# Projection weights requested before a stage begins, cosine steps interleaved with token copies, and four context tiles requested before the latent stores

### What is the reference?

```python
def reference(...):
    cos, sin = axial_rope(x_sample.shape[1])
    xc, xs = x_prompt, x_sample
    for layer in range(DEPTH):                       # DEPTH = 2
        mod_c = modulation(c_ctx[None, :], w_mod[layer], b_mod[layer])
        mod_s = modulation(c, w_mod[layer], b_mod[layer])
        hc = adaln(xc, mod_c[0], mod_c[1])
        hs = adaln(xs, mod_s[0], mod_s[1])
        # even layer: z = h @ w_in_even, split into q, k, v, u, v_b; attention beside a gated MLP
        # odd layer:  z = h @ w_in_odd,  split into q, k, v; windowed attention (latent), dense (context)
        out_c, kc, vc = mixer(hc, w_in, ..., w_out)
        out_s, _, _ = mixer(hs, w_in, ..., w_out, rope=(cos, sin), ctx_kv=cache)
        xc = xc + mod_c[2] * out_c
        xs = xs + mod_s[2] * out_s
        xc = xc + mod_c[5] * conv_ffn(adaln(xc, mod_c[3], mod_c[4]), w_up, conv_w, conv_b, w_down)
        xs = xs + mod_s[5] * conv_ffn(adaln(xs, mod_s[3], mod_s[4]), w_up, conv_w, conv_b, w_down)
    return (xc, xs, new_k_attn, new_v_attn, new_k_swa, new_v_swa)
```

### What was edited?

Four things are done. The projection loads of a stage enter the list behind the loads of the stage before, and the last down block asks for three loads ahead instead of two, so that up to three of the next stage's entries are requested beside the last down blocks. The memset of ones in `VA` moves to the front of its stage, before the loads that are left. Of the ten vector steps of the cosine table nine are put between the copies of token tiles 0 to 8; the last stays where all ten were. Four buffers `xpt` on the memory of the rotary tables take the context tiles; the first four are requested behind the last latent barrier, ahead of the latent stores.

```diff
--- before.py
+++ after.py
@@ -223,15 +223,17 @@
         tb = [o.tile("m8", 4, (("a_lx" if h == 0 else "d_lx"), n)) for h in range(2)]
         o.add("loadx", n=n, grp=grp, t=t, tb=tb)
 
-    o.add("rope", dst="S", i=0)
+    o.add("rope", dst="S", i=0, part=None)
     for b in range(4):
         for t in range(3 * b, 3 * b + 3):
             loadx("S", t)
+            if t < 9:
+                o.add("rope", dst="C", i=1, part=t)
         mod(0, b, first_mods[b])
     o.add("modfin", L=0, j0=8, n=o.count["mod"] - 1)
     for t in range(12, 16):
         loadx("S", t)
-    o.add("rope", dst="C", i=1)
+    o.add("rope", dst="C", i=1, part=9)
     o.add("consts")
     o.add("bar", n=o.num("bar"))
 
@@ -362,6 +364,15 @@
             if next(active[0], "end") == "end":
                 active.pop(0)
 
+    def proj_loads(st):
+        st.lkv = o.load("col", st=st, c0=st.KOFF, w=st.WKV)
+        st.lu = o.load("col", st=st, c0=768, w=512) if st.even else None
+        st.lvb = o.load("col", st=st, c0=1280, w=512) if st.even else None
+        st.lq = [o.load("q", st=st, m=m) for m in range(st.NQC // 4)]
+        st.hold = None if st.even or not st.S else o.load("hold", st=st)
+
+    stages = [Stage(grp, L) for grp in ("S", "P") for L in range(2)]
+    proj_loads(stages[0])
     for grp in ("S", "P"):
         T = TS if grp == "S" else TP
         if grp == "P":
@@ -369,25 +380,23 @@
                 loadx(grp, t)
             o.add("bar", n=o.num("bar"))
         for L in range(2):
-            st = Stage(grp, L)
+            st = stages.pop(0)
             S = st.S
             o.add("begin", st=st)
             st.last, st.lastk, st.bias = {}, {}, {}
-            lkv = o.load("col", st=st, c0=st.KOFF, w=st.WKV)
-            lu = o.load("col", st=st, c0=768, w=512) if st.even else None
-            lvb = o.load("col", st=st, c0=1280, w=512) if st.even else None
-            lq = [o.load("q", st=st, m=m) for m in range(st.NQC // 4)]
-            st.hold = None if st.even or not S else o.load("hold", st=st)
+            lkv, lu, lvb, lq = st.lkv, st.lu, st.lvb, st.lq
             ml1 = [o.load("mod", L=l, blk=b) for l, b in latent_mods(st)]
             wout = [o.load("wout", st=st, cb=cb) for cb in range(2)]
             nsb = 2 if S else 1
             ffn = [{"u": [o.load("up", st=st, u=u) for u in range(FC // 2)], "d": [o.load("down", st=st, co=co) for co in range(KC)]} for _ in range(nsb)]
+            if stages:
+                proj_loads(stages[0])
+            o.add("vones", st=st)
             o.need(st.hold or lq[-1], ahead=0)
             st.ada0 = o.count.get("ada", 0)
             o.add("shift", st=st)
             for _ in ada(st, 0):
                 pass
-            o.add("vones", st=st)
             gens = []
             for blk in range(st.nblk):
                 part = []
@@ -598,7 +607,8 @@
                 o.add("fin", **late)
                 active = [a2(st, 1, pc, None) for pc in plans[sbi + 1][0]] if sbi + 1 < len(sblocks) else []
                 for co in range(KC):
-                    ld = o.need(ffn[sbi]["d"][co])
+                    last = stages and sbi + 1 == len(sblocks) and co == KC - 1
+                    ld = o.need(ffn[sbi]["d"][co], ahead=3 if last else 2)
                     for wi, (c0, N, at, ln) in enumerate(windows):
                         n = o.num("dn")
                         m, mf = o.tile("bank5", 5, ("d_dn", n))
@@ -608,6 +618,8 @@
                 while active:
                     step_gens(active, 1)
                 o.add("bar", n=o.num("bar"))
+        if grp == "S":
+            o.add("early", n=o.count["lx"])
         for t in range(T // 128):
             n = o.num("sx")
             tb = [o.tile("m8", 4, (("a_sx" if h == 0 else "d_sx"), n)) for h in range(2)]
@@ -717,6 +729,14 @@
 
 
     xst = [ar.alloc("xst", [128, 1024], F32) for _ in range(4)]
+    after_xst = ar.top
+    ar.top = rope_at
+    xpt = [ar.alloc("xpt", [128, 1024], F32) for _ in range(4)]
+    assert ar.top <= rope_end
+    ar.top = after_xst
+
+    def token_tile(s):
+        return (xst if s["grp"] == "S" else xpt)[s["t"] % 4]
 
 
     buf = {}
@@ -877,7 +897,7 @@
                         pe.wait_ge(sg[name], key)
                     for cc in range(4):
                         c = 4 * h + cc
-                        i = nc.tensor.transpose(bank(m % 4)[:, cc * 128:(cc + 1) * 128], xst[s["t"] % 4][:, c * 128:(c + 1) * 128], ident[:])
+                        i = nc.tensor.transpose(bank(m % 4)[:, cc * 128:(cc + 1) * 128], token_tile(s)[:, c * 128:(c + 1) * 128], ident[:])
                     i.then_inc(*sg["p_lx"].mark((s["n"], h)))
             elif k == "cache" and s["t"] < 4:
                 st = s["st"]
@@ -1064,7 +1084,7 @@
                 ac(out=tmp_s[:, 4:5], in_=tmp_s[:, 3:4], func=AF.Exp, scale=-LN_THETA / 16.0).then_inc(*sg["a_set"].mark("inv"))
                 act.wait_ge(sg["d_set"], ("t", CVEC))
                 ac(out=scT[:].rearrange("p c r -> p r c"), in_=cT[:].rearrange("p (r c) -> p r c", r=2), func=AF.Silu).then_inc(*sg["a_set"].mark("sc"))
-            elif k == "rope":
+            elif k == "rope" and s["part"] in (None, 9):
                 act.wait_ge(sg["d_rope"], (s["i"], "x"))
                 ac(out=(ropeS if s["dst"] == "S" else ropeC)[:], in_=tmp_h[:], func=AF.Sin).then_inc(*sg["a_rope"].mark(s["i"]))
             elif k == "consts":
@@ -1245,25 +1265,34 @@
                 d, i = sg["d_rope"], s["i"]
                 shift = 0.0 if s["dst"] == "S" else float(np.pi / 2)
                 dst = (ropeS if s["dst"] == "S" else ropeC)[:]
-                dve.wait_ge(sg["d_set"], "ang")
-                if i:
-                    dve.wait_ge(sg["a_rope"], i - 1)
-                tsc(out=tmp_h[:], in0=tmp_g[:], scalar1=shift, scalar2=1.0 / TWO_PI, op0=ALU.add, op1=ALU.mult).then_inc(*d.mark((i, 0)))
-                dve.wait_ge(d, (i, 0))
-                v.tensor_copy(out=tmp_i2[:], in_=tmp_h[:]).then_inc(*d.mark((i, 1)))
-                dve.wait_ge(d, (i, 1))
-                v.tensor_copy(out=tmp_h[:], in_=tmp_i2[:]).then_inc(*d.mark((i, 2)))
-                dve.wait_ge(d, (i, 2))
-                tsc(out=tmp_h[:], in0=tmp_h[:], scalar1=-TWO_PI, scalar2=shift, op0=ALU.mult, op1=ALU.add).then_inc(*d.mark((i, 3)))
-                dve.wait_ge(d, (i, 3))
-                tt(out=tmp_h[:], in0=tmp_h[:], in1=tmp_g[:], op=ALU.add).then_inc(*d.mark((i, 4)))
-                for j, sgn in enumerate((1.0, -1.0)):
-                    dve.wait_ge(d, (i, 4 + 2 * j))
-                    tsc(out=dst, in0=tmp_h[:], scalar1=sgn, scalar2=PI, op0=ALU.mult, op1=ALU.is_gt).then_inc(*d.mark((i, 5 + 2 * j)))
-                    dve.wait_ge(d, (i, 5 + 2 * j))
-                    stt(out=tmp_h[:], in0=dst, scalar=-sgn * TWO_PI, in1=tmp_h[:], op0=ALU.mult, op1=ALU.add).then_inc(*d.mark((i, 6 + 2 * j)))
-                dve.wait_ge(d, (i, 8))
-                tsc(out=tmp_h[:], in0=tmp_h[:], scalar1=PI, scalar2=-PI, op0=ALU.min, op1=ALU.max).then_inc(*d.mark((i, "x")))
+                for part in (range(10) if s["part"] is None else [s["part"]]):
+                    if part == 0:
+                        dve.wait_ge(sg["d_set"], "ang")
+                        if i:
+                            dve.wait_ge(sg["a_rope"], i - 1)
+                        tsc(out=tmp_h[:], in0=tmp_g[:], scalar1=shift, scalar2=1.0 / TWO_PI, op0=ALU.add, op1=ALU.mult).then_inc(*d.mark((i, 0)))
+                    elif part == 1:
+                        dve.wait_ge(d, (i, 0))
+                        v.tensor_copy(out=tmp_i2[:], in_=tmp_h[:]).then_inc(*d.mark((i, 1)))
+                    elif part == 2:
+                        dve.wait_ge(d, (i, 1))
+                        v.tensor_copy(out=tmp_h[:], in_=tmp_i2[:]).then_inc(*d.mark((i, 2)))
+                    elif part == 3:
+                        dve.wait_ge(d, (i, 2))
+                        tsc(out=tmp_h[:], in0=tmp_h[:], scalar1=-TWO_PI, scalar2=shift, op0=ALU.mult, op1=ALU.add).then_inc(*d.mark((i, 3)))
+                    elif part == 4:
+                        dve.wait_ge(d, (i, 3))
+                        tt(out=tmp_h[:], in0=tmp_h[:], in1=tmp_g[:], op=ALU.add).then_inc(*d.mark((i, 4)))
+                    elif part < 9:
+                        sgn = 1.0 if part < 7 else -1.0
+                        dve.wait_ge(d, (i, part - 1))
+                        if part % 2:
+                            tsc(out=dst, in0=tmp_h[:], scalar1=sgn, scalar2=PI, op0=ALU.mult, op1=ALU.is_gt).then_inc(*d.mark((i, part)))
+                        else:
+                            stt(out=tmp_h[:], in0=dst, scalar=-sgn * TWO_PI, in1=tmp_h[:], op0=ALU.mult, op1=ALU.add).then_inc(*d.mark((i, part)))
+                    else:
+                        dve.wait_ge(d, (i, 8))
+                        tsc(out=tmp_h[:], in0=tmp_h[:], scalar1=PI, scalar2=-PI, op0=ALU.min, op1=ALU.max).then_inc(*d.mark((i, "x")))
             elif k == "mod":
```

(7 more changed lines are left out.)

### What did one profiled run look like?

The page is one execution under the profiler, slowest core; times in us unless marked ns, Lnnn a source line. Parts: engine busy times, 40 slices in busy tenths (PEclk is TensorE's granted clock), DMA queues, the critical chain, the costliest instruction groups (busy, mean ns, idle before and its releaser), DMA issues.

```text
span 3084.5 us, 48947 instructions; the slowest of 8 cores (3062.2 to 3084.5 us)
## 1 busy us (share of the span) xinstructions
PE 2685.3 (87%) x15511; PEld 1451.0 (47%) x15677; DVE 1824.8 (59%) x3086; ACT 1695.1 (55%) x2345; POOL 866.2 (28%) x859
## 2 busy tenths in 40 slices
PE   3587999989999997889988999999676999667999
PEld 3343333336666663434434666666333444343444
DVE  5565222258947934768876973882345881455872
ACT  1365999926625613679973652660364650483540
POOL 1222000014424424453331551550101441201540
PEclk9798999999999998999999999999888999888999
DMA  8501532025675566012231666556912555613665
GB/s 165 68 2 24 85 46 39 1 28 69 74 84 66 69 67 55 1 30 40 40 55 17 75 75 76 72 62 73 199 33 34 77 65 57 67 30 42 78 71 92
DMA packets 383106, 185.21 MB, mean 60 GB/s; under 512 B 192184, under 2 KB 376456, under 8 KB 382856
## 3 DMA queue, kind: packets, MB, share of 16 engines
q0 software_dynamic: 365056, 151.01, 41.9%
q1 hardware_dynamic: 17800, 31.06, 3.0%
HBM read 317.31 MB, written 15.73 MB: 108 GB/s over the span
## 4 chain that ended last, share of the span: by engine, by line
PE 51%; DVE 18%; issue 13%; ACT 11%; DMA 4%; POOL 2%; SPq 1%; DVEq 1%; ACTq 0%; another core or an unknown queue 0%; POOLq 0%
PE psall L848 40%; DVE zt L1497 7%; ACT PT L1141 6%; PE psall L922 3%; PE psall L992 2%; PE psall L1010 2%; DVE rl L1426 2%; DVE rl L1442 2%; DMA xst<-xs 1%; DVE QA L1447 1%; PE psall L934 1%; DVE zt L1499 1%; DMA ring<-w_in_even 1%; PE psall L1028 1%; DMA ys<-xst 1%
## 5 line engine op out<-in xcount | busy, mean ns | idle before, releaser
L848 PE MATMUL psall<-h,ring 128*128 128x343 bf16 (+2 forms) x5604 | 923.8, 327 | 22.5 <-ACT h L1175 16.4
L848 PEld LDWEIGHTS psall<-h,ring 128*128 128x128 bf16 x5632 | 548.3, 97 | 398.9 <-issue 28.6
L1184 ACT ACTIVATE zt<-psall,cwT 128x342 f32<-128x342 f32 (+1 forms) x704 | 471.6, 670 | 390.1 <-PE psall L848 237.0
L1141 ACT ACTIVATE PT<-psall,negB 128x1536 bf16<-128x1536 f32 (+1 forms) x464 | 590.4, 1347 | 45.0 <-PE psall L992 36.2
L1617 POOL TENSOR_TENSOR actT<-zt,zt 128x342 bf16<-128x342 f32 (+1 forms) x352 | 353.2, 1003 | 486.1 <-ACT zt L1191 362.2
L1499 DVE SCALAR_TENSOR_TENSOR zt<-psall,cwT,zt 128x342 f32<-128x342 f32 (+1 forms) x704 | 434.9, 618 | 75.7 <-DVE zt L1497 3.2
L848 PE MATMUL psall<-actT,ring 128*128 128x341 bf16 (+2 forms) x2802 | 465.6, 327 | 12.1 <-POOL actT L1617 7.6
L1497 DVE SCALAR_TENSOR_TENSOR zt<-psall,cwT,zt 128x342 f32<-128x342 f32 (+1 forms) x704 | 430.6, 612 | 48.5 <-ACT zt L1184 42.4
L848 PEld LDWEIGHTS psall<-actT,ring 128*128 128x128 bf16 x2816 | 274.6, 98 | 198.1 <-issue 15.1
L1010 PE MATMUL psall<-PT,VA 128*128 128x512 bf16 (+3 forms) x1419 | 330.1, 344 | 43.0 <-DVE QA L1447 22.6
L1503 DVE SCALAR_TENSOR_TENSOR xT<-psall,modT,xT 128x342 f32<-128x342 f32 (+1 forms) x128 | 79.0, 617 | 358.9 <-PE psall L848 358.9
(11 more groups left out here) (180 smaller groups left out, 2561.5 us busy)
## 6 DMA issues: line engine op xcount, KB each, us to landing
ring<-w_up POOLq DMA_DIRECT2D x132, 512.0 KB, 7.9
ring<-w_down POOLq DMA_DIRECT2D x48, 704.0 KB, 8.3
ring<-w_mod POOLq DMA_DIRECT2D x24, 1024.0 KB, 8.8
xst<-xs SPq DMA_DIRECT2D x16, 512.0 KB, 7.8
ys<-xst SPq DMA_DIRECT2D x16, 512.0 KB, 5.4
ring<-w_in_even POOLq DMA_DIRECT2D x4, 1024.0 KB, 17.5
ring<-w_in_odd POOLq DMA_DIRECT2D x32, 128.0 KB, 11.4
ring<-w_out_odd POOLq DMA_DIRECT2D x16, 256.0 KB, 6.8
```

The source lines that it names most:

```text
L848: last = mm(out, lhsT=l, rhs=r, start=(i == 0), stop=(i == len(pairs) - 1))
L1141: ac(out=b["PT"][s["x"] % 4][:, lo:hi], in_=score_banks(st, s["p"], lo, hi), func=AF.Exp, bias=negB[:, st.L:st.L + 1], scale=0.125).then_i ...
L1184: ac(out=b["zt"][s["x"] % 7][:, 0:ln], in_=bank5(s["m"])[:, first:first + ln], func=AF.Identity, bias=cwT[:, st.L, 3, jc:jc + 1], scale=cw ...
```

### How long did it take before?

| | |
|---|---|
| measured times | 3080.7, 3177.93, 3197.02 us |
| profiled execution, its own time | 3086.44 us |
| its span (slowest core; all cores) | 3084.5 us (3062.2 to 3084.5) |
| granted TensorE clock, all cores | 0.953 to 0.957 |
| busy share PE / DVE / ACT / POOL | 87% / 59% / 55% / 28% |
| chain of waits, by engine | PE 51%, DVE 18%, issue 13%, ACT 11%, DMA 4%, POOL 2% |
| stages begin (their first square on ScalarE) | 106.34, 1170.21, 2200.15, 2623.38 us |
| issue of the 16 latent stores (512 KB each) | 22.71 us from 2155.06 us |

### What happened to the run time?

Faster: a run takes 0.84% less time than it did.

The kernel after takes 0.9916 of the time before (95% interval 0.9897 to 0.9936): 3053.95 to 3057.64 us in its undisturbed executions against 3080.7 to 3083.77 us. The plain median of all its executions is 3144.43 us, because in half of its executions the clock of one or both dies fell, as it does in some of the kernel before; the ratio leaves such executions out on both sides.

A forecast was written before the change was run, and what follows sets the result against it. TensorE was taken to bound most of the kernel, its matmuls unchanged; gains at five stage-start gaps, 13 + 11 + 2 + 4 + 6 = 36 us, were applied to the lowest time, 3080.7 us, giving a stated 3047 us, range 3025 to 3150.

The forecast's parts named there:

- the largest term: Start: nine cosine steps between token copies save some 15 us, the memset before weight loads returns about 2; net 13 us.
- the other four terms: Gains at second latent stage (10 to 12 us), latent to context (1 to 2), and the context stages (4 and 6).
- The fear that late copies would hold up TensorE: Late copies push TensorE into more waits for freed banks; with load and store contention everything is given back, about 3110 us.
- The second latent stage: Odd weights there and memset at the front let the first rotary product run near 1186, not 1197.47: 10 to 12 us.
- Latents to context: First context tile's 3.53 us wait saved, but 2 MB of loads beside 8 MB of stores return up to 5; net 1 to 2.
- The first context stage: Chain shows 14.16 us of weight loading, mostly covering squares, sums and hT, which remain; 4 us counted as gain.
- The second context stage: Chain shows 11.68 us of weight loading, mostly covering squares, sums and hT, which remain; 6 us counted as gain.

### Why was the prediction right, and where its terms missed?

The prediction was a gain of 36 us, 1.2%, to 3047 us, with the time within 2% of before. It came out at about 26 us, 0.84%, 3054 to 3058 us. The direction and the largest term were right, and the other four terms were too large. The number has a slip too: 36 us off the lowest time of 3080.7 us is 3044.7 us, not 3047 us. The range of 3025 to 3150 us would have held an unchanged kernel as well, so it bears out none of the terms; the intervals between the stages do that. The medians of the cores hold two gains that nobody forecast and that look like luck: 1.6 us because token tiles landed earlier, and 2.5 us in the second latent stage's output projection, where five cores had been granted a clock of 0.94 before and none was after; with the memset of ones held back, four cores had 0.94 there again.

**The main cause.** Most of the gain is the cosine of the rotary table: nine of its ten vector steps now run while VectorE waits for token tiles. With this part alone the kernel took 0.9951 of the time before (0.9934 to 0.9968), 15 us, and the first stage began at 87.5 us instead of 102.8 us. ScalarE's idle time in front of the cosine fell from 16.95 to 1.77 us. The prediction forecast 15 us here less 2 us for the memset ahead of the first weight loads, net 13 us. Measured in the full change: 15.2 us less between the last token copy and the stage's begin on every core, and 1.5 us lost in the stage. That loss is the one foreseen: the chain of waits runs through the memset of 2.23 us and then the weight load. The fear that late copies would hold up TensorE did not come true: with the steps moved alone the last copy was done at 81.8 us, against 81.9 us before, since the stretch is paced by token loads.

**The second latent stage, 10 to 12 us forecast, 4.3 us measured.** This is the step that failed. The prediction put the memset of ones at the front of the stage as if it cost nobody anything there. In fact VectorE's cast of the modulation shift starts beside it and takes 4.93 us where it took 0.69 us; VectorE's squares, the sums and `hT` wait behind it, and `hT` begins 4.7 us later in the stage. In the four stages the cast took 2.82, 4.93, 1.49 and 2.37 us beside memsets of 2.23, 4.37, 0.96 and 1.81 us: each time the memset and about 0.55 us. With the memset held back until the squares were done, the cast took 0.69 us everywhere, this stage was 3.2 us shorter, and the kernel took 0.9889 of the time before (0.9866 to 0.9911). The four stages were together 8.6 us shorter, but not by the cast alone: 1.8 us of it are the first latent stage, where the memset also no longer held up the weight loads. With the early loads alone and the memset in its old place in the order, the cast of this stage was 4.93 us as well: in the odd stages it is the early loads that expose it, as no load issues are left ahead of the memset.

By the Trainium skill, SBUF — State Buffer, section Who interferes with whom, GpSimd and VectorE share a pair of ports that one instruction takes whole while the other blocks, and a cast is among the operations of VectorE that can want it. The trace agrees: the cast of 4.93 us ended 0.55 us behind the memset of 4.37 us that ran beside it. The same section says that a vector instruction with one SBUF input, outside the two-port modes, does not contend. The trace agrees: the eight `hT` steps, whose second input comes from PSUM, took 5.36 us in the kernel before with 1.4 us of the memset beside them and 5.36 us in the second latent stage of the kernel after with none.

A second reason is the choice of core. The forecast was sized on the slowest core, where GpSimd had stood still for 7.04 us before its last weight issue and the stage took 186.3 us to its first scores. On the others the same stall was 2.1 to 9.7 us and the stage took 180.5 to 187.4 us. After the change all eight need 179.2 to 179.6 us. So the core of the forecast gained about 7 us there, the cores with the longest stage 8 us and those with the shortest 1 us; the median gained 4.3 us.

**Latents to context, 2 us forecast, none measured.** The interval went from 48.0 to 48.6 us. The forecast named both sides, the saved wait for the first tile and the stores slowed by 2 MB of loads, and the second was as large as the first: the last store landed 28.7 us behind the last down eviction before and 33.8 us after (medians of the cores), 5.1 us more, and the last context tile landed 45.1 us behind it in both kernels. With the early tiles undone the interval was 47.2 us and the kernel took 0.9915 of the time before, as with them.

**The first context stage, 4 us forecast, 0.2 us measured.** The chain named a weight load of 14.16 us there, and the prediction took 4 us of it for real. On the slowest core TensorE's first products began 1.0 us after the first step of `hT` was done, and a later one had waited 1.50 us for weights, as the timeline of the kernel before shows:

```profile
2206.57 5.36 DVE L1337 SCALAR_TENSOR_TENSOR hT<-xT,modT,psall 128x512 bf16<-128x512 f32 x8 [3.25 <-ACT psall L1089]
...
2208.30 0.35 PE L848 MATMUL psall<-hT,ring 128*128 128x1 bf16 x8 [4.46 <-DMA ring<-w_in_even]
...
2215.79 0.94 PE L848 MATMUL psall<-hT,ring 128*128 128x1 bf16 x32 [1.50 <-DMA ring<-w_in_even]
...
2218.68 9.46 PE L848 MATMUL psall<-hT,ring 128*128 128x512 bf16 x31 [0.22 <-issue]
```

Only three of the eight cores had the later wait at all (1.50 to 2.83 us). The next products, for the gating MLP's u, began 18.5 us behind the stage's begin before and 19.0 us after, on the slowest cores. After the change the chain runs through the longer cast (1.49 us), the squares, `hT` and the key's own evictions instead. Without the long cast the stage gained 0.2 us more, and with the early loads alone, where the cast took 0.69 us, it took 105.3 us against 104.9 us before: the weights hardly bound it. The granted clock differed too, but does not explain it: in the 6 us from the stage's begin it was 1.00 (2.4 GHz) before and 0.58, mostly the lower level of 1.2 GHz, after, on the slowest cores, behind the same transposes of the last token tiles; yet the two cores of the kernel after with 0.58 and 0.55 had its shortest stages (102.7 and 102.4 us), and those with 0.72 or 0.73 needed 104.6 to 106.9 us. The stage varies by 4.5 to 5.3 us from core to core in every kernel of this case, and what makes it do so stays open.

**The second context stage, 6 us forecast, 3.9 us measured.** The weights were a real wait here: on the slowest core the first product began 5.3 us after the first step of `hT` was done. What is missing is again what VectorE ran beside GpSimd at the stage's begin: the cast took 2.37 us beside the memset instead of 0.69 us, and VectorE's four squares took 3.32 us beside GpSimd's squares of the next tokens instead of 2.49 us, so that `hT` began 2.7 us later in the stage. With the memset held back until VectorE's squares were done, both were as before and the stage gained 7.3 us on the kernel before (95.8 to 88.5 us), more than forecast.

### What carries over to other kernels?

Before an operation is moved to a free engine or to an earlier time, look at what starts beside it on the other engines: here 4.37 us of memset moved over a 0.69 us cast at the head of the critical chain made the cast 4.24 us longer and the stage 3.2 us, and begun 3.2 us later in the stage it cost nothing. A load in the chain of waits is worth at most the waits that ended last behind it (about 2.5 us of a 14.16 us load, and on most cores less), and the gain should be sized on several cores when their spans differ by more than the gain. Loads put ahead of stores that already fill a stretch move the wait instead of removing it.

### What did the runs show of the hardware?

VectorE's casts and its squares both took longer beside some work of GpSimd, and its `hT` steps did not. The long cast was there to be seen before the change: in context stage 2 a cast of 512 columns took 4.08 us beside a GpSimd product, and 0.43 us in the same stage without one. Timeline of the kernel before:

```profile
2645.98 4.03 POOL L1594 TENSOR_TENSOR QA<-xT 128x512 bf16<-128x512 f32 x4
2646.23 4.08 DVE L1355 CAST KT<-tF 128x512 bf16<-128x512 f32 x1
...
2653.78 0.43 DVE L1355 CAST KT<-tF 128x512 bf16<-128x512 f32 x1
```

The early loads also took away most of the difference between cores: begin to first scores in context stage 2 was 95.1 to 98.9 us before and 91.8 to 92.1 us after. The stall of GpSimd between its last two weight issues (2.1 to 9.7 us by core) is gone with it. Why one core stalled longer than another was not found.
